# Norm of x interleaved with the projection to va, wider staging buffers, and weight rewriting in small whole-row blocks

## What was changed

The chunks of va come first. The norm of a token block, its transposes and the va matmuls of a block four steps earlier alternate in one joint stage, and va takes its items by token blocks of 512 and then by chunk; the reciprocal root is taken by Ln and Exp on ScalarE instead of a Sqrt there and a reciprocal on VectorE. Six instead of four buffers hold x, cos and sin are loaded in step 20 of 36, and part of the constants behind the first x. A staging buffer of q, k and gates holds two tiles (1024 tokens) and is stored once; v has eight staging buffers instead of four. The rewriting goes in 240 blocks of 128 whole rows: one after each second item of stage B from the fourth chunk on, 40 in stage C, the rest in stage D, on GpSimd's queue. Stage G loads halves of 512 whole rows, and a matmul that reads a matrix waits for all of it.

```diff
-W_SEGS = [('qa', 0, 768), ('ka', 768, 768), ('va', 1536, 768), ('qn', 2304, 512), ('kn', 2816, 512),
+W_SEGS = [('va', 1536, 768), ('qa', 0, 768), ('ka', 768, 768), ('qn', 2304, 512), ('kn', 2816, 512),
...
-    wcv_d = dscr("wcv", [len(PRE), 6, 128, 4096], BF16)
+    wcv_d = dscr("wcv", [len(PRE), 3, 128, 8, D], BF16)
...
-            e.dma_start(out=wcv_d[k // 6, k % 6].rearrange("p (c f) -> p c f", f=512),
-                        in_=expert_chunk(PRE[k // 6], k % 6)).then_inc(cv_st, 16)
-        N_CONV = 6 * len(PRE)
+            n, m, c = k // 24, k % 24 // 8, k % 8
+            e.dma_start(out=wcv_d[n, m, :, c, :], in_=(wg_d, wu_d, wd_d)[m][PRE[n], c * 128:(c + 1) * 128, :]).then_inc(cv_st, 16)
+        N_CONV = 24 * len(PRE)
...
-        xt = sring(esA, "xt", 4, [128, D], F32)
+        xt = sring(esA, "xt", 6, [128, D], F32)
...
-        stg = sring(esB, "stg", NSTG, [128, 512], BF16)
-        vst = sring(esB, "vst", 4, [128, 4, CW], BF16)
+        vst = sring(esB, "vst", NVST, [128, 4, CW], BF16)
+        stg = sring(esB, "stg", NSTG, [128, 1024], BF16)
...
+        for tb in range(8):
+            for ci in range(3):
+                for t in range(4 * tb, 4 * tb + 4):
+                    itemsB.append((len(itemsB), ci, 'v', t, tb))
...
+        def A_norm_act(e, t):
...
+            e.activation(out=junk[:], in_=xt[k][:], func=AF.Square, accum_out=ss[k][:]).then_inc(a_ss, 1)
...
+            e.activation(out=ll[k][:], in_=ss[k][:], func=AF.Ln, scale=1.0 / D, bias=EPS).then_inc(a_ln, 1)
...
+            e.activation(out=rr[k][:], in_=ll[k][:], func=AF.Exp, scale=-0.5).then_inc(a_rr, 1)
...
+        def va_items(s):
+            return range(3 * (s - 4), 3 * (s - 4) + 3) if s >= 4 else ()
...
+        def AB_act(e):
+            for t in range(3):
+                A_norm_act(e, t)
+            for s in range(NT + 4):
+                if s + 3 < NT:
+                    A_norm_act(e, s + 3)
+                for n in va_items(s):
+                    j = itemsB[n][3]
+                    if j % 2 == 0:
+                        B_v_act(e, n, j)
...
+        def AB_pe(e):
+            e.wait_ge(cstb_rdy, 1)
+            for s in range(NT + 4):
+                if s < NT:
+                    k = s % 3
+                    e.wait_ge(a_xn, s + 1)
+                    if s >= 2:
+                        e.wait_ge(a_ht, s - 1)
+                    for c in range(8):
+                        ins = e.transpose(tp[s % 2][:, c, :], xn[k][:, c * 128:(c + 1) * 128], ident_b)
+                    ins.then_inc(a_tr, 1)
+                if s >= 4:
+                    e.wait_ge(a_ht, 4 * ((s - 4) // 4 + 1))
+                for n in va_items(s):
+                    B_mm_pe(e, n)
...
         def B_pool(e):
-            e.wait_ge(a_ht, NT)
             e.wait_ge(cs_ld, 32)
-            for i in range(NB + 2):
+            for i in range(NB1, NB + 2):
...
-                    if n == first_of[ci] and ci >= 3:
-                        convert_next(e, 3)
...
+                    if n % 2 == 0:
+                        e.wait_ge(b_mm, n + 1)
+                        convert_next(e, 1)
...
+        def B_store(e, n, dst, r0, tb):
+            k = npair[n] % NSTG
+            e.dma_start(out=dst[r0:r0 + 128, (tb - 1) * 512:(tb + 1) * 512], in_=stg[k][:]).then_inc(stg_st[k], 16)
...
+        def C_pool(e):
+            for w in range(40):
+                e.wait_ge(c_win, w + 4)
+                convert_next(e, 1)
...
                 e.tensor_tensor(out=Eh[h % 4][:], in0=Eh[h % 4][:], in1=negm[:], op=ALU.add).then_inc(d_eh, 1)
+                if h >= 3:
+                    convert_next(e, 6)
+            convert_next(e, N_CONV)
...
-        wbg = sring(esG, "wbg", 12, [128, 8, 512], BF16)
+        wgu = sring(esG, "wgu", 4, [128, 8, D], BF16)
+        wdn = sring(esG, "wdn", 2, [128, 8, D], BF16)
...
                 if j < 4:
-                    e.wait_ge(g_pu, 8 * (x - 2) + 4 * (j // 2 + 1))
+                    e.wait_ge(g_pu, 8 * (x - 1))
                 else:
-                    e.wait_ge(g_dn, 8 * (x - 2) + 4 * (j - 3))
+                    e.wait_ge(g_dn, 8 * (x - 1))
```

More of the change, by code:

```diff
@@ L219, in build_program @@
         esA.close()
[L220 to L300, removed]
         msps = pring(esB, "msps", 2, [128, 512], F32)
@@ L308, in build_program @@
         t2 = sring(esB, "t2", 2, [128, 512], F32)
-        stg = sring(esB, "stg", NSTG, [128, 512], BF16)
-        vst = sring(esB, "vst", 4, [128, 4, CW], BF16)
+        stg = sring(esB, "stg", NSTG, [128, 1024], BF16)
         esB.close()
+        a_xld = sems("a_xld", 6)
+        a_ss = sem("a_ss")
+        a_ln = sem("a_ln")
+        a_rr = sem("a_rr")
+        a_xn = sem("a_xn")
+        a_tr = sem("a_tr")
+        a_ht = sem("a_ht")
+        cs_ld = sem("cs_ld")
+        w_ld = sems("w_ld", 4)
         b_mm = sem("b_mm")
@@ L367, in build_program, with v_slot, v_stage, v_free @@
             if kd != 'v':
-                c_st[n % NSTG] += 1
-            nv_act[n], nv_dve[n], ng[n], nq[n], nd[n], nvs[n] = c_va, c_vd, c_g, c_q, c_d, c_vs
-            nst[n] = c_st[n % NSTG]
-        def v_stage(vs_i, j):
-            return vst[vs_i % 4][:, j % 4, :]
+                npair[n] = c_pair
+                if b % 2 == 0:
+                    c_st[c_pair % NSTG] += 1
+                nst[n] = c_st[c_pair % NSTG]
+                if b % 2 == 1:
+                    c_pair += 1
+            nv_act[n], nv_dve[n], ng[n], nq[n], nd[n], nvs[n] = c_va, c_vd, c_g, c_q, c_d, c_vs
+        def v_slot(n, j):
+            return nvs[n] if j % 4 == 3 else nvs[n] + 1
+        def v_stage(n, j):
+            return vst[v_slot(n, j) % NVST][:, j % 4, :]
+        def v_free(e, n, j):
+            k = v_slot(n, j)
+            if k > NVST:
+                e.wait_ge(vst_st[k % NVST], 16 * ((k - 1) // NVST))
+        def stage(n, tb):
+            return stg[npair[n] % NSTG][:, (tb % 2) * 512:(tb % 2) * 512 + 512]
+        def stg_free(e, n, tb):
+            if tb % 2 == 0 and nst[n] > 1:
+                e.wait_ge(stg_st[npair[n] % NSTG], 16 * (nst[n] - 1))
         def psA_free(e, n):
@@ L385, in psA_free, with load_wchunk, load_x @@
                 e.wait_ge(b_nrm, nq[n])
-        def stg_free(e, n):
-            if nst[n] > 1:
-                e.wait_ge(stg_st[n % NSTG], 16 * (nst[n] - 1))
+        def load_wchunk(e, ci):
+            nm, col0, off = chunks[ci]
+            if ci >= 4:
+                e.wait_ge(b_mm, chunk_end[ci - 4])
+            e.dma_start(out=wbf[ci % 4][:],
+                        in_=win_d[:, col0:col0 + CW].rearrange("(c p) n -> p c n", p=128)).then_inc(w_ld[ci % 4], 16)
+        def load_x(e, t):
+            if t >= 6:
+                e.wait_ge(a_xn, t - 5)
+            e.dma_start(out=xt[t % 6][:], in_=x_d[t * 128:(t + 1) * 128, :]).then_inc(a_xld[t % 6], 16)
@@ new lines, in A_norm_act @@
+        def A_norm_act(e, t):
+            k = t % 6
+            e.wait_ge(a_xld[k], 16 * (t // 6 + 1))
+            if t >= 1:
+                e.wait_ge(a_ln, t)
+            e.activation(out=junk[:], in_=xt[k][:], func=AF.Square, accum_out=ss[k][:]).then_inc(a_ss, 1)
+            e.wait_ge(a_ss, t + 1)
+            if t >= 6:
+                e.wait_ge(a_rr, t - 5)
+            e.activation(out=ll[k][:], in_=ss[k][:], func=AF.Ln, scale=1.0 / D, bias=EPS).then_inc(a_ln, 1)
+            e.wait_ge(a_ln, t + 1)
+            if t >= 6:
+                e.wait_ge(a_xn, t - 5)
+            e.activation(out=rr[k][:], in_=ll[k][:], func=AF.Exp, scale=-0.5).then_inc(a_rr, 1)
@@ new lines, in B_v_act, with B_v_dve, B_v_sp @@
+        def B_v_act(e, n, j):
+            e.wait_ge(b_mm, n + 1)
+            if j % 4 == 0:
+                v_free(e, n, j)
+            e.copy(out=v_stage(n, j), in_=psA[n % 3][:, 0:CW]).then_inc(b_vact, 1)
+        def B_v_dve(e, n, j):
+            e.wait_ge(b_mm, n + 1)
+            if j % 4 == 1:
+                v_free(e, n, j)
+            e.tensor_copy(out=v_stage(n, j), in_=psA[n % 3][:, 0:CW]).then_inc(b_vdve, 1)
+        def B_v_sp(e, n, j):
+            nm, col0, off = chunks[itemsB[n][1]]
+            vc = V_COL[nm] + off
+            e.wait_ge(b_vact, nv_act[n])
+            e.wait_ge(b_vdve, nv_dve[n])
+            e.dma_start(out=v_d[(j - 3) * 128:(j + 1) * 128, vc:vc + CW].rearrange("(a p) c -> p a c", p=128),
+                        in_=vst[nvs[n] % NVST][:]).then_inc(vst_st[nvs[n] % NVST], 16)
@@ new lines, in B_mm_pe @@
+        def B_mm_pe(e, i):
+            n, ci, kd, j, tb = itemsB[i]
+            if n == first_of[ci]:
+                e.wait_ge(w_ld[ci % 4], 16 * (ci // 4 + 1))
+            if n >= 3:
+                psA_free(e, n - 3)
+            ps = psA[n % 3]
+            wb_ = wbf[ci % 4]
+            if kd == 'v':
+                for c in range(8):
+                    ins = e.matmul(ps[:, 0:CW], lhsT=hT[:, c, j * 128:(j + 1) * 128], rhs=wb_[:, c, :],
+                                   start=(c == 0), stop=(c == 7))
+            else:
```

(114 more changed lines are left out.)

88 lines of the change are left out of this document (44 added, 44 removed).

## The program it belongs to

```python
h = rms_norm(x, norm1_g)
qa, ka, va, qn, kn, vn, ga, gn = split(h @ w_in)   # 768,768,768, 512,512,512, 1024,1024
qa, ka = rotary(rms_norm(qa)), rotary(rms_norm(ka))  # per head of 64
y_a = dilated_attention(qa, ka, va) @ w_dil_branch   # three groups of heads, dilation 1, 4, 16
qn, kn = rms_norm(qn), rms_norm(kn)
y_b = neighbourhood_attention(qn, kn, vn, rpb) @ w_na_branch
x = x + (sigmoid(ga) * y_a + sigmoid(gn) * y_b) @ w_out
h2 = rms_norm(x, norm2_g)
# each expert takes its 512 best tokens; silu(x w_gate) * (x w_up) @ w_down, scaled, added back
x = x + expert_choice_ffn(h2, w_router, w_gate, w_up, w_down)
```

## The kernel as it stood

| | before |
|---|---|
| time, median of 3 runs (lowest to highest) | 2683.35 us (2680.82 to 2700.19) |
| profiled execution: its own time | 2684.86 us |
| profiled execution: span of the slowest core | 2683.3 us |
| busy: TensorE matmuls / VectorE / ScalarE / GpSimd | 79% / 38% / 36% / 22% of the span |
| chain that ended last: TensorE / DMA / VectorE | 47% / 22% / 12% of the span |
| chain, stores of sigmoid gates (`sgT<-sb_stg`) | 9% of the span |
| chain, stores of v (`vtok<-sb_vst`) | 5% of the span |
| DMA bytes moved by the core | 403.20 MB |

### Profiler output for the unedited kernel

The page is one execution under the profiler, slowest core; times in us unless marked ns, Lnnn a source line. Parts: engine busy times, 40 slices in busy tenths (PEclk is TensorE's granted clock), DMA queues, the critical chain, the costliest instruction groups (busy, mean ns, idle before and its releaser), DMA issues.

```text
span 2683.3 us, 43258 instructions; the slowest of 8 cores (2637.8 to 2683.3 us)
## 1 busy us (share of the span) xinstructions
PE 2110.2 (79%) x14841; PEld 1146.8 (43%) x14841; DVE 1016.6 (38%) x1594; ACT 965.9 (36%) x1600; POOL 600.4 (22%) x542
## 2 busy tenths in 40 slices
PE   2688888888798861992488499992299999999997
PEld 1333347334633320551244267772144444444443
DVE  3588861233100000584144366654523232323210
ACT  3566631565132220662366134340023222222221
POOL 3344521101111000001322133312221313132311
PEclk9999999999999985986689699995599999999998
DMA  9426999999999999415531456649066989999993
GB/s 256 119 63 78 140 135 148 144 140 143 148 149 149 146 138 183 128 61 118 111 104 26 119 197 215 214 167 199 26 188 196 174 250 173 250 171 223 213 148 63
DMA packets 269748, 403.20 MB, mean 150 GB/s; under 512 B 15200, under 2 KB 227168, under 8 KB 257760
## 3 DMA queue, kind: packets, MB, share of 16 engines
q0 software_dynamic: 141344, 176.28, 47.8%
q1 hardware_dynamic: 106784, 198.98, 29.8%
q10 hardware_dynamic: 21408, 25.17, 3.2%
HBM read 419.35 MB, written 169.87 MB: 220 GB/s over the span
## 4 chain that ended last, share of the span: by engine, by line
PE 47%; DMA 22%; DVE 12%; issue 8%; ACT 5%; ACTq 3%; POOL 1%; another core or an unknown queue 1%; DVEq 1%; SPq 0%; POOLq 0%
DMA sgT<-sb_stg 9%; PE ps_psG L1510 7%; PE ps_psG L1516 7%; PE ps_psG L1528 7%; DMA vtok<-sb_vst 5%; PE ps_psX L1142 4%; PE ps_psA L409 4%; DVE sb_stg L514 3%; DMA out<-sb_yst,sb_idx_all 3%; ACTq L935 2%; DMA sb_xt<-x 2%; DVE sb_t L509 2%; PE ps_lgp L1119 2%; PE ps_psE L1157 2%; PE ps_psA L405 2%
## 5 line engine op out<-in xcount | busy, mean ns | idle before, releaser
L409 PE MATMUL ps_psA<-sb_hT,sb_wbf 128*128 128x512 bf16 x2304 | 534.7, 381 | 79.1 <-ACT sb_stg L446 27.9
L409 PEld LDWEIGHTS ps_psA<-sb_hT,sb_wbf 128*128 128x128 bf16 x2304 | 216.4, 98 | 363.2 <-issue 137.1
L1510 PE MATMUL ps_psG<-sb_xinT,sb_wbg 128*128 128x512 bf16 x1024 | 243.5, 381 | 2.7 <-ACT sb_yst L1565 2.7
L1516 PE MATMUL ps_psG<-sb_xinT,sb_wbg 128*128 128x512 bf16 x1024 | 242.9, 380 | 0.0
L1593 DVE TENSOR_TENSOR sb_actT<-sb_sa,ps_psG 128x512 bf16<-128x512 f32 x128 | 88.0, 687 | 370.1 <-PE ps_psG L1516 344.8
L1528 PE MATMUL ps_psG<-sb_wbg,sb_actT 128*128 128x512 bf16 x1024 | 223.6, 379 | 1.6 <-DVE sb_actT L1593 1.6
L1553 ACT ACTIVATE sb_sa<-ps_psG 128x512 f32<-128x512 f32 x128 | 76.5, 598 | 338.9 <-PE ps_psG L1510 334.6
L1444 POOL DMA_INDIRECT out<-sb_yst,sb_idx_all x64 | 100.9, 1577 | 396.2 <-issue 283.8
L405 PE MATMUL ps_psA<-sb_wbf,sb_hT 128*128 128x256 bf16 x1280 | 156.1, 286 | 39.6 <-ACT sb_vst L442 36.8
L405 PEld LDWEIGHTS ps_psA<-sb_wbf,sb_hT 128*128 128x128 bf16 x1280 | 129.6, 102 | 66.2 <-issue 45.6
L1516 PEld LDWEIGHTS ps_psG<-sb_xinT,sb_wbg 128*128 128x128 bf16 x1024 | 100.5, 98 | 121.9 <-issue 1.9
(11 more groups left out here) (153 smaller groups left out, 3325.3 us busy)
## 6 DMA issues: line engine op xcount, KB each, us to landing
sb_wbg<-wcv SPq DMA_DIRECT2D x60, 1024.0 KB, 11.3
sb_xt<-x SPq DMA_DIRECT2D x64, 512.0 KB, 5.4
qkT<-sb_stg SPq DMA_DIRECT2D x160, 128.0 KB, 11.1
wcv<-w_gate POOLq DMA_DIRECT2D x20, 1024.0 KB, 46.4
wcv<-w_up POOLq DMA_DIRECT2D x20, 1024.0 KB, 41.2
wcv<-w_down POOLq DMA_DIRECT2D x20, 1024.0 KB, 52.7
sgT<-sb_stg SPq DMA_DIRECT2D x128, 128.0 KB, 15.7
sb_sg<-sgT ACTq DMA_DIRECT2D x8, 2048.0 KB, 11.0
```

The lines of the kernel that those rows point to most:

```text
L409: ins = e.matmul(ps[:], lhsT=wb_[:, c, j * 128:(j + 1) * 128], rhs=hT[:, c, tb * 512:(tb + 1) * 512], start=(c == 0), stop=(c == 7))
L1510: ins = e.matmul(pa[:], lhsT=wbg[ga_][:, c, fc * 128:(fc + 1) * 128], rhs=xT[:, c, :], start=(c == 0), stop=(c == 7))
L1516: ins = e.matmul(pu[:], lhsT=wbg[up_][:, c, fc * 128:(fc + 1) * 128], rhs=xT[:, c, :], start=(c == 0), stop=(c == 7))
```

## Timing with the edit

Run time went down by 2.7%.

| | before | after |
|---|---|---|
| time, median of 4 runs (lowest to highest), same chip | 2689.66 us (2680.82 to 2700.19) | 2615.46 us (2606.54 to 2853.97) |
| ratio to the kernel before, 95% interval | | 0.9732 (0.9684 to 0.9781) |
| profiled execution: its own time / span | 2684.86 / 2683.3 us | 2608.27 / 2606.7 us |

By the ratio the change took some 72 us off, not the 153 us of the forecast.

What follows compares the result with a forecast made beforehand. The first 1,018 us were taken as held in turn by x's load and norm, TensorE, and late stores. Savings of 68 + 15 + 50 + 20 = 153 us off 2683 gave 2530 us, range 2480 to 2595.

Steps and rivals of the forecast that it cites:

- The joint norm and va stage: Front of the kernel: norm and va, interleaved, should take about 150 us against 218, minus 68 us.
- Stalls on stores should mostly go: Projection to vn and gates: with rewriting spread out and fewer gate stores, vn loses 15 us and the gates 50.
- Rows are twice as long: Rewriting of expert weights: longer rows, named among the reasons for fewer store stalls, with no size of its own.
- the gate term: Gate stage: 1,024 matmuls are 226 us and it takes 288, so minus 62 us at best, 50 as likely.
- The first V load of attention: Start of attention: this load, 49.03 us on the chain behind the last rewriting, should lose about 20 us.
- The expert loads keep nearly a whole expert of lead, so no change there: Expert stage G: loads run nearly a whole expert ahead, so its time was forecast to stay unchanged.
- The slower way, blocks in attention that hold back its loads: Attention and output projection: 64 pieces delay loads, adding 192 us, 2722 us in all; unlikely, slower by over 1% given 0.02.

## Looking back

### Why the prediction was wrong

The kernel became 2.7% faster, 2615.46 us against 2689.66, where 2530 us had been forecast. What it gained lies in two places (means of the cores): the projections up to kn end at 565 us instead of 648, and the stretch from the end of the gates to the end of the dilated attention takes 199 us instead of 239. The rest of the forecast gain did not come, for one main reason: in the projection to vn and in the gates as much rewriting was done as before, 96 blocks of 240 where it had been the worth of 93, so that stores went on holding TensorE there. With the 32 blocks of vn left out, vn took 60 us instead of 87 and the gates 221 instead of 246. In addition two orders of transfers became worse, in the neighbourhood attention and in the experts. With these three costs taken out in one kernel (32 of the 240 blocks not done), the slowest core took 2534.7 us, in one execution. That this is near the forecast is luck: against the kernel before, its means are 83 us shorter at the front (forecast 68), 42 in vn and the gates (65) and some 20 to the end of the dilated attention (20).

- **The joint norm and va stage, forecast to save 68 us: right, and undersized.** It ends at 139 to 145 us, near the 150 forecast. Put one after the other again, norm and va alone made the projections up to kn end 37 us later, with the kernel at a ratio of 0.9884 to before. The other 46 us are a norm that ends some 7 us earlier, a va that takes 85 us with TensorE busy throughout where it had taken 114 to 124, and some 6 us in the chunks of q and k. That va gained because the rewriting no longer ran beside it is argued, since it also got eight staging buffers instead of four.
- **"Stalls on stores should mostly go", with 65 us in vn and the gates: this step failed.** The forecast spread 176 blocks over the whole projection. But a block was issued after each second item, and vn's items are short: two take 1.8 us of TensorE. So vn had 27 blocks' worth of rewriting where it had 24 before, and the gates 68 and 69. The DMA share of vn was 1.05 (1.09 before), the v stores landed after 32 to 40 us instead of 15 to 17, single issues of them took up to 26 us, and vn became longer, 79 us to 87. The backlog held the first gate stores too, and the gates stayed at 246 us. With the 32 blocks of vn left out a v store landed after 2.3 us, and TensorE was busy for all but a few us of both stages. For the gates the wider buffers did what was forecast once the backlog was gone: stores still took some 15 us to land, at a DMA share of 1.09, without holding TensorE.
- **"Rows are twice as long": little came of it.** GpSimd's queue moved its bytes in a third fewer packets and 5.5% less time; a rewriting packet of twice the size took 173 ns instead of 98.
- **The size of the gate term was read from one core.** The forecast took 288 us of gates from core 7, which ended last, and some 13 of them came after its last gate matmul. The mean of the cores was 245 us, so that even the 221 us of gates without any stall could take only 24 us off a typical core, and another core can be the last then.
- **The first V load of attention, 20 us: right in kind, undersized.** The load fell from 59 to 16 us on the mean of the cores, and the stretch to the end of the dilated attention by 40 (14 between the two slowest cores). Before, the rewriting had run on for 87 to 120 us past the last gate matmul, beside attention's loads; now it ran on for 4 to 15. Part of this was paid for in vn and the gates: with the blocks of vn left out, and so with faster gates, the rewriting ran on for 14 to 42 us and 15 us of the gain went again.
- **"The expert loads keep nearly a whole expert of lead, so no change there": failed.** The lead sufficed for the matmuls, but not for what comes behind the loads. A matrix is now free only when all of it has been used, so six f32 loads are issued in the 18 us ahead of a scatter on the same queue, and the scatter's first packet started 24 us after its issue, when those of the loads ended. The next expert waited for the scatter, and on one core of each pair three or four experts took 50 to 55 us instead of 45. By columns again, these loads left every core at 736 us for the stage, against up to 768.
- **The slower way, blocks in attention that hold back its loads, was named with the wrong condition.** It asked for full DMA engines; the DMA share of the neighbourhood attention was 0.47. But six blocks stood ahead of each of the last four bias loads in one queue, and the stage went from 205 to 227 us. With the same blocks behind the loads it took 208. The Trainium skill's page "DMA: Bandwidth & Descriptors", section "Two DMAs through the same engine are not ordered", says that within one queue of one DMA engine the descriptors start in order; the trace agrees, since a bias load behind six blocks had its first packet 9.1 us after its issue, as those of the blocks ended, and one without blocks after 1.2 us.

### What to carry to other kernels

Background traffic that is issued by items runs as fast as the items do: divide its bytes by the length of each stage, above all the stage with the shortest items, and not by the sum of the stages, and count what each stage carried before, which need not be what was issued in it. Before a transfer is cut up or moved, look at what is issued behind it on the same queue, and whether anything waits for that; an early free of half a buffer was worth nothing to the loads here and much to the scatter behind them. More staging buffers help as long as they cover the time that a store takes to land; that time has to be read with the background traffic running. A gain in a stage that differs from core to core is sized on the mean of the cores as well as on the slowest, since the core that ends last can change.

### What the runs showed of the hardware

The f32 to bf16 rewriting in DRAM costs nearly by bytes at these sizes: 98 ns for a packet of 1,024 bytes written and 173 ns for 2,048 (medians while qa and ka run).

On GpSimd's queue a transfer stands behind what was issued before it: the first packets of a scatter started 24 us after its issue, behind six f32 loads, and those of three bias loads 7 to 11 us after theirs behind six blocks each, 2 to 4 us without blocks (means of the cores).

A store's time to land depends on what runs beside it, and its issue can take long as well: a v store of 256 KB landed after 2.3 us without rewriting beside it, and after 32 to 40 us with 27 blocks in the stage (medians of each core); its issue took 0.36 us, and up to 16 to 26 us.

Cores of a pair part ways under the same program. In the changed kernel stage G took 768 and 738 us on cores 0 and 1, 757 and 738 on 2 and 3, 766 and 737 on 4 and 5, 765 and 740 on 6 and 7; which core of a pair is the slow one differs from run to run. The Trainium skill's "HBM Reference", section "Specifications (TRN2)", says that the two cores of a memory domain share its bandwidth. The pattern by pairs agrees with that, but no run here had one core of a pair idle, so it is not shown. With the f32 loads by columns the split in stage G was gone, 736 us on all eight.

TensorE's granted clock fell with its stalls: 0.87 in vn, a mean between the level of 2.4 GHz and that of 1.2, where it was busy for 65.00 of 93 us; and 1.00, all at 2.4 GHz, with the blocks left out, where it was busy for 56.49 of 59.
